# The weights of the gathered expert slots, made per two slots in place of four

**Profiler page.** How to read it: one execution, slowest core, us unless ns; L and a number is a source line. 1 busy time by engine, 2 the same in 40 slices (tenths; PEclk the granted TensorE clock), 3 DMA queues, 4 the chain that set the end, 5 groups by cost and what they waited for, 6 DMA issues and landing times. The chain is left out here.

```text
span 4874.9 us, 43296 instructions
## 1 busy us (share of the span) xinstructions
PE 3939.6 (81%) x11988; PEld 1946.7 (40%) x11988; DVE 3262.2 (67%) x9814; ACT 1045.2 (21%) x3152; POOL 1523.5 (31%) x1702
## 2 busy tenths in 40 slices
PE   6876788878877878877699997688878888788776
PEld 4445543333333333333256666433333333333332
DVE  0144756777777777777536666467777777777776
ACT  2112411111111111111145554111111111111111
POOL 0112313333333333333232232023333333333332
PEclk8887999998989989988899998899999989999888
DMA  9332439999999999999911111289999999999998
GB/s 378 119 115 98 169 150 400 410 403 382 412 396 398 414 386 409 413 383 376 341 35 48 42 30 38 78 364 406 405 403 415 406 390 416 395 405 416 388 394 349
DMA packets 278822, 1508.53 MB, mean 309 GB/s; under 512 B 32579, under 2 KB 81803, under 8 KB 111421
## 3 DMA queue, kind: packets, MB, share of 16 engines
q0 software_dynamic: 188512, 1347.29, 68.6%
q1 hardware_dynamic: 87772, 141.82, 8.4%
q10 hardware_dynamic: 2304, 16.78, 0.8%
HBM read 1484.84 MB, written 20.94 MB: 309 GB/s over the span
## 5 line engine op out<-in xcount | busy, mean ns | idle before, releaser
L835 PE MATMUL psall<-work 128*128 128x512 f32 x5088 | 2510.3, 640 | 635.3 <-ACT work L727 610.6
L573 DVE CUSTOM_DVE_ANT_0 work<-work,psall 128x1024 f32<-128x1024 f32 x1280 | 1558.9, 1218 | 737.4 <-DMA work<-in_p_uv,idx 731.4
L474 POOL DMA_INDIRECT work<-in_p_uv,idx x1280 | 1214.4, 949 | 2475.1 <-PE psall L835 2142.6
L835 PEld LDWEIGHTS psall<-work 128*128 128x128 f32 x5088 | 1012.9, 204 | 2065.7 <-issue 1211.1
L727 ACT ACTIVATE work<-ident,work 128x128 f32<-128x128 f32 x1272 | 406.4, 390 | 744.1 <-DVE work L594 739.6
L720 ACT ACTIVATE work<-work 128x4 f32<-128x4 f32 x320 | 66.1, 207 | 2036.9 <-DVE work L582 2036.9
L802 PE MATMUL psall<-work 128*128 128x512 f32 x640 | 324.4, 596 | 2.5 <-ACT work L685 1.3
L1682 PE MATMUL psall<-work 128*128 128x512 f32 x640 | 284.3, 597 | 16.1 <-ACT work L1774 12.3
L802 PEld LDWEIGHTS psall<-work 128*128 128x128 f32 x640 | 123.3, 193 | 159.2 <-issue 155.4
L1682 PEld LDWEIGHTS psall<-work 128*128 128x128 f32 x640 | 119.6, 192 | 152.7 <-issue 152.7
L1878 DVE TENSOR_TENSOR work<-psall,work 128x128 f32<-128x128 f32 x560 | 116.4, 283 | 52.3 <-ACT work L1793 52.3
(11 more groups left out here) (292 smaller groups left out, 3908.3 us busy)
## 6 DMA issues: line engine op xcount, KB each, us to landing
work<-in_w_ada SPq DMA_DIRECT2D x96, 384.0 KB, 5.6
work<-in_p_uv,idx POOLq DMA_INDIRECT x1280, 8.6
work<-in_o_w_in SPq DMA_DIRECT2D x40, 512.0 KB, 7.0
work<-in_p_w_qT SPq DMA_DIRECT2D x32, 512.0 KB, 7.9
wqk_rows<-work ACTq DMA_DIRECT2D x16, 1024.0 KB, 7.8
work<-wqk_rows SPq DMA_DIRECT2D x8, 2048.0 KB, 10.9
work<-in_w_ada SPq DMA_DIRECT2D x16, 768.0 KB, 9.7
work<-mod_rows SPq DMA_DIRECT2D x16, 512.0 KB, 8.3
```

Source lines behind the costliest of these rows:

```text
L474: nc.gpsimd.indirect_dma_start(m.uv[n % RING], None, uv_flat, bass.IndirectOffsetOnAxis(ap=e, axis=0)).then_inc(s.ud[n % RING].h, 16)
L573: nc.vector.tensor_tensor_reduce(u, u, m.h2p[:, :], 1.0, 0.0, ALU.mult, ALU.add, m.d32[:, col(n):col(n) + 1]).then_inc(s.ufree.h, 1)
L835: q = nc.tensor.matmul(o[:, k * 512:(k + 1) * 512], m.dgb[:, n % DIAGS, :], m.uv[b][:, D + k * 512:D + (k + 1) * 512], start=(n % SLOTS == ...
```

**Old kernel.**

| | before |
|---|---|
| median of 3 runs | 4887.27 us |
| profiled execution: time, span | 4876.69 us, 4874.9 us |
| PE busy | 3939.6 us (81%) |
| DVE busy | 3262.2 us (67%) |
| POOL busy | 1523.5 us (31%) |
| ACT busy | 1045.2 us (21%) |
| granted TensorE clock, mean | 0.915 of full speed |
| gathers of U and V (L474) | 1280 issues, median 8.6 us to landing |
| dots (L573) | 1280, 1218 ns each |

**Reference program.**

```python
def peer(h, P, l):                       # PEER_HEADS = 8, PEER_TOPK = 16, PEER_NKEYS = 128
    q = (x @ P['p_w_q'][l]).reshape(m, PEER_HEADS, 2, PEER_DKEY)
    s = jnp.einsum('mhpd,hpnd->mhpn', q, P['p_sub_keys'][l]).astype(F32)
    top_s, top_i = lax.top_k(s, PEER_TOPK)
    ...                                  # best 16 of the 16*16 sums of the two halves
    gate = jax.nn.softmax(best_s, axis=-1)
    u, v = P['p_u'][l], P['p_v'][l]      # 16384 experts, one row of u and one of v each

    def block(args):
        xb, eb, gb = args
        act = jax.nn.gelu(jnp.einsum('pd,phkd->phk', xb, u[eb]).astype(F32)) * gb
        return jnp.einsum('phk,phkd->pd', act.astype(xb.dtype), v[eb])
```

**Patch.** The group of slots whose weights are made together (`GRP`) goes from four to two. The second half of a group's weights is made in the same pass of the loop as the first, after the pieces of top-k of that slot, and no longer after the next group's first dot. The number of last slots whose V rows VectorE adds stays four, under a name of its own (`TAIL`). ScalarE's other jobs between the groups keep their place within a step.

```diff
-GRP = 4
+GRP = 2
+TAIL = 4
...
-    BY_PE = N - GRP
+    BY_PE = N - TAIL
...
-            open_group = None
             for g in range(STEPS):
...
                     dot(n)
-                    if n % GRP == 0 and n:
-                        after_exp(n // GRP - 1, open_group)
                     if n % GRP == GRP - 1:
-                        open_group = before_exp(n // GRP)
+                        k = before_exp(n // GRP)
                     if g != 2 or j >= 6:
                         for _ in zip(range(3 if g == 2 else 2), ahead):
                             pass
+                    if n % GRP == GRP - 1:
+                        after_exp(n // GRP, k)
...
-            after_exp(GROUPS_N - 1, open_group)
             added(last)
...
-                if q == GROUPS_N - 1:
+                if GRP * q >= BY_PE:
                     return
...
-                    if k == 0 and i in (4, 5, 6, 7) and more:
+                    if k == 1 and i in (4, 5, 6, 7) and more:
                         scored(t + 1, i - 4)
-                    if k == 2 and g + 2 < STEPS:
+                    if k == 5 and g + 2 < STEPS:
                         gate_exp(g + 2)
```

More of the change, by code:

```diff
@@ L742, in _ @@
                     group(g * TOPK // GRP + k)
-                    if k == 0 and i in (4, 5, 6, 7) and more:
+                    if k == 1 and i in (4, 5, 6, 7) and more:
                         scored(t + 1, i - 4)
-                    if k == 2 and g in (1, 2):
+                    if k == 5 and g in (1, 2):
                         scored(0, g + 1)
-                    if k == 2 and i == 1 and more:
+                    if k == 5 and i == 1 and more:
                         statistics(t + 1)
-                    if k == 2 and early and t == last and 1 <= i < 1 + last:
+                    if k == 5 and early and t == last and 1 <= i < 1 + last:
                         statistics_early(i - 1)
-                    if k == 2 and g + 2 < STEPS:
+                    if k == 5 and g + 2 < STEPS:
                         gate_exp(g + 2)
```

**Estimate beforehand.** Gathers were taken to bound both PEER stretches at 2.61 us a slot; with 2.55 us expected after the change, 0.06 us on 1280 slots saves 77 us, giving 4810 us, with 4745 to 4885 us in 8 cases of 10.

**Effect.** Run time went down by 1.7%.

The time fell from 4882.52 us to 4795.09 us (medians of four runs each, 4867.18 to 4888.3 before, 4791.83 to 4800.58 after): a ratio of 0.9827, with a 95% interval of 0.98 to 0.9853. That is 87 us, where 77 us were forecast. The profiled execution took 4792.68 us, its span 4790.9 us; the mean granted clock of TensorE rose from 0.915 to 0.95.

The account below looks back on a forecast made before the run.

Parts of the forecast that it names:

- Gathers bound the stretch, and DMA can give back at most 0.12 us a slot: Both PEER stretches: gathers take 2.61 us a slot against a possible 2.49 us; at most 154 us on 1280 slots.
- Buffers are held shorter and gathers go out more evenly: Ring buffers: a group's first slot waits for one more dot, not three; weights skip the next group's dot; no separate size.
- VectorE's own work rises from 2.08 to 2.44 us a slot: VectorE in the PEER stretches: extra groups add 0.30 us, waits for ScalarE's exponential 0.06 us, ending just under DMA's 2.49 us.
- The way to the other side: VectorE waits for the exponential every pair, bounding at 2.68 us a slot: 90 us more, 4977 us; slower by over 0.5%: 0.13.
- With two engines so close, lumps of one cost the other something: 2.55 us in place of 2.49 us: PEER stretches: VectorE at 2.44 and DMA at 2.49 us a slot disturb each other, so 2.55 us was taken.
- Shorter pauses cost TensorE's clock less: PEER stretches: TensorE's short pauses should cost its clock less than before (0.71 in the stretch at 1520 us); no time given.

**Why the prediction was right.**

The main cause of the 87 us: the kernel before let its ring buffers go a little too late, so that too few gathers were on their way when a long pause of GpSimd ended, and the change lets them go sooner. (A slot is one gather of 1.05 MB with its dot product, a step 16 slots, a tile eight steps; the ring held nine slots.) That the ring was just short is shown from both sides. With one buffer taken from the kernel before, eight in place of nine, the time rose from 4879 to 5393 us. With only the second half of the weights moved right behind the group's own dots, and groups of four as before, the way from the start of a slot's dot to the refill of its buffer fell from 14.8 to 13.1 us, the granted clock of TensorE stayed low (0.93 in the stretch from 1000 to 2300 us, 0.92 before), and the time fell to 4791 us: the whole gain.

How short it was shows at the end of GpSimd's pauses of more than 5 us, worked out from the issue and landing times in the traces. In the kernel before there are 80 (the first 20 slots of each layer left out here and below), and at their end mostly two gathers are still on their way, the last of them 3.8 us from landing on average; the shortest time from issue to landing in this kernel was 5.3 us. So the gathers in flight ran low rather than out, and the rate dropped behind the pause, from 425 to 298 GB/s around one pause of 7.79 us. With the move alone there are 64 such pauses, with mostly three gathers left and 5.2 us; with eight buffers in the kernel before 156, with mostly one and 1.5 us.

**Gathers bound the stretch, and DMA can give back at most 0.12 us a slot.** Right. The pace came from 2.64 to 2.57 us a slot between 1000 and 2300 us and the rate from 398 to 409 GB/s; stretches of 20 us run at 420 GB/s.

**Buffers are held shorter and gathers go out more evenly.** Right as the mechanism, but more was credited to it than it needed. Pairs with the second half of their weights still behind the next pair's first dot gave 4799 us, the move with groups of four 4791 us, both parts together 4795 us: each is enough alone. The time from a gather's issue to its dot went from 9.3 to 15.2 us, and seven buffers in the changed kernel, which take 4.9 us of that away again, cost only 31 us.

**VectorE's own work rises from 2.08 to 2.44 us a slot.** The rise is about right, its start slightly off: 498 slots in 1300 us were taken from the pace of a shorter stretch, while 492 gathers were issued, which makes (1300 - 264.1) / 492 = 2.11 us and would have made 2.47 us of the sum. Measured after the change: (1300 - 67.8) / 505 slots = 2.44 us, 0.33 us more in place of 0.36, the exponential's wait in it 97 times in some 252 pairs. The way to the other side, VectorE standing for ScalarE in every pair, did not come about: 31.6 us of such waits in 1300 us.

**With two engines so close, lumps of one cost the other something: 2.55 us in place of 2.49 us.** The number is near the 2.57 us measured; it was a choice and not worked out, and that it came so near is in part luck. As the reason for the whole 2.57 us it is not borne out: the move alone has VectorE at (1300 - 218.8) / 505 = 2.14 us a slot and has the same 505 gathers in those 1300 us. But such lumps do cost something in the kernel after. Its worst stretch in the rows above, 1460 to 1480 us with 359 GB/s, is one: VectorE was busy for 19.21 of the 20 us. The two operations that normalise the next tile (L495, L496) stood between the two dots of a pair, so that its weights came late, and GpSimd stood 7.32 us for the buffer of that pair's first slot; from 1470 to 1474 us TensorE ran at a clock of 0.50, and the rate was 213 GB/s (timelines of VectorE and GpSimd, and the row of that stretch):

```profile
1461.57 1.27 DVE L495 SCALAR_TENSOR_TENSOR work<-x,rs,work 128x1024 f32<-128x1024 f32 x1
1462.87 1.23 DVE L496 TENSOR_TENSOR work<-work 128x1024 f32<-128x1024 f32 x1
1472.35 0.94 POOL L475 DMA_INDIRECT work<-in_p_uv,idx  x1 [7.32 <-PE psall L834]
1470.00:1474.00 4.00, 4.00 (x6) 1.69 (x5) 3.79 (x14) 0.90 (x3) 0.94 (x1) 0.50 0.55 213
```

By these rows such a place costs an estimated 20 x (1 - 359 / 420) = 2.9 us. Of the kernel's 19 pauses of more than 5 us, six stand at this same slot, in the third step of the three middle tiles of both layers. What else keeps the pace above 2.49 us is open; no run was made on that.

**Shorter pauses cost TensorE's clock less.** The clock did rise, from 0.92 to 0.97 in the stretch, but the gain does not need it: the move alone gave it all at 0.93. Matmuls added to the kernel before brought the clock to 0.96 and 29 us, a third of the gain; GpSimd's pauses of more than 5 us fell from 80 to 47, while the mean way from dot to refill stayed at 14.8 us. In the kernel before, three steps of the middle tiles had no such pause, at a clock of 0.99 to 1.00, and took 2.52 to 2.54 us a slot with the late release. So late release hurt where bursts ran at the lower clock, and a higher clock is a second way to the same end. The sum took no separate term for it, and did not need one.

**What to carry to other kernels.**

A ring that is freed in bursts needs a stock of loads in flight that covers its long pauses. Where it falls short, a buffer is worth a great deal (514 us here for one); where it has enough, little (31 us for two), so two ways of freeing earlier don't add up. Look at what is still on its way when a long pause between issues ends, against the time that a load needs to land, not at the DMA share or at a mean alone. Take the cheapest change that is enough: here moving three instructions brought as much as making the groups smaller, without the 296 us of extra work for VectorE. Extra work on an engine that waits for the same transfers cost nothing that these runs could tell while that engine's sum stayed below their pace (2.44 against 2.57 us a slot); no run took it beyond.

**What the runs showed of the hardware.**

The DMA share hardly tells a ring that falls short from one that does not: 0.99 at 398 GB/s and 1.00 at 409 GB/s, in the same stretch of the two kernels; the GB/s and the count of gathers do. Over a long stretch the share fell only where the shortage was gross, to 0.91 at 347 GB/s with eight buffers in the kernel before.

Gathers of 8 KB rows ran at 420 GB/s in an undisturbed stretch of 20 us, one core alone. The Trainium skill, page "DMA: Bandwidth & Descriptors", section "Specifications", gives some 358 GB/s as the limit of HBM per core and 435 GB/s as that of the fabric; with one core alone the rate here stood near the second and well above the first.
